# In the experts, the streamed weight columns and their sums run from last to first

## The edit

In the experts, `three` is given its streamed operand and its PSUM destination with the last dimension reversed. The stationary operand, the order of the matmuls, all waits, and all readers of the sums stay as they are. Column c of a block is still summed into column c of the bank.

```diff
@@ product
-                            ins = three(bank, xg_hi[:, k, :], xg_lo[:, k, :], hi[:, kk, :], lo[:, kk, :],
+                            ins = three(bank[:, ::-1], xg_hi[:, k, :], xg_lo[:, k, :], hi[:, kk, ::-1], lo[:, kk, ::-1],
                                         k == 0, k == KT - 1)
@@ down
-                                ins = three(ps[:, 5 + n, :], h_hi[j % 2][:, f, :], h_lo[j % 2][:, f, :], hi[:, m, ns],
-                                            lo[:, m, ns], j == 0 and f == 0, j == STEPS - 1 and f == 3)
+                                ins = three(ps[:, 5 + n, ::-1], h_hi[j % 2][:, f, :], h_lo[j % 2][:, f, :],
+                                            hi[:, m, ns][:, ::-1], lo[:, m, ns][:, ::-1], j == 0 and f == 0,
+                                            j == STEPS - 1 and f == 3)
@@ last_slot
-                            ins = three(ps[:, 5 + n, :], h_hi[j % 2][:, f, :], h_lo[j % 2][:, f, :], hi[:, m, ns],
-                                        lo[:, m, ns], False, m == 1)
+                            ins = three(ps[:, 5 + n, ::-1], h_hi[j % 2][:, f, :], h_lo[j % 2][:, f, :],
+                                        hi[:, m, ns][:, ::-1], lo[:, m, ns][:, ::-1], False, m == 1)
```

## What the kernel has to compute

```python
FFN_EXPERT, N_EXPERTS, TOP_K = 3584, 8, 2

def swiglu(h, w_gate, w_up, w_down):
    return (jax.nn.silu(h @ w_gate) * (h @ w_up)) @ w_down

def moe_swiglu(h, w_router, w_gate, w_up, w_down):
    logits = (x @ w_router).astype(jnp.float32)          # x: 256 rows of 1024
    top_logit, top_idx = lax.top_k(logits, TOP_K)
    gates = jax.nn.softmax(top_logit, axis=-1)
    ...                                                  # rows sorted by expert
    ys = lax.map(run, (xs, block_expert)).reshape(L, D)  # run = swiglu with that expert's weights
    out = jnp.zeros((T, D), h.dtype).at[rows_token].add(ys * rows_gate[:, None])
```

## Where the time went without the edit

| what | value |
|---|---|
| median of 3 executions | 1453.59 us (1450.02 to 1453.8) |
| the profiled execution, its span | 1451.5 us |
| PE busy | 1421.8 us, 98% of the span |
| PEld busy | 1206.2 us, 83% |
| DVE busy | 1115.6 us, 77% |
| ACT busy | 944.7 us, 65% |
| chain that ended last | PE 92%, DVE 3%, ACT 3%, DMA 1% |
| DMA | 446.72 MB, mean 308 GB/s |

### One profiled run, no edit

How to read it: one execution, slowest core, us unless ns; L and a number is a source line. 1 busy time by engine, 2 the same in 40 slices (tenths; PEclk the granted TensorE clock), 3 DMA queues, 4 the chain that set the end, 5 groups by cost and what they waited for, 6 DMA issues and landing times.

```text
span 1451.5 us, 19593 instructions
## 1 busy us (share of the span) xinstructions
PE 1421.8 (98%) x7384; PEld 1206.2 (83%) x7384; DVE 1115.6 (77%) x863; ACT 944.7 (65%) x866; POOL 52.8 (4%) x78
## 2 busy tenths in 40 slices
PE   8899999999999999999999999999999999999997
PEld 8787899998887888888888888888888888888886
DVE  4565544456775799898889889879888888987987
ACT  5654444434664877687677777767768768677774
POOL 1000100000000410000000000000000000000002
PEclk9999999999999999999999999999999999999999
DMA  9834675555531599999999999999999999999993
GB/s 273 273 122 130 229 259 175 182 196 189 189 117 58 171 400 394 394 397 395 393 363 394 398 348 392 398 348 391 395 393 347 396 394 344 393 398 354 396 397 136
DMA packets 205253, 446.72 MB, mean 308 GB/s; under 512 B 8448, under 2 KB 42400, under 8 KB 205200
## 3 DMA queue, kind: packets, MB, share of 16 engines
q1 hardware_dynamic: 200144, 428.34, 80.3%
q0 software_dynamic: 5056, 17.66, 3.7%
HBM read 432.86 MB, written 13.11 MB: 307 GB/s over the span
## 4 chain that ended last, share of the span: by engine, by line
PE 92%; DVE 3%; ACT 3%; DMA 1%; issue 0%; DVEq 0%; SPq 0%; ACTq 0%
PE ps L1680 29%; PE ps L1682 28%; PE ps L1681 28%; PE ps L2286 2%; DMA raw<-in_w_in_a_dram 1%; ACT w_hi L589 1%; DVE w_lo L1054 1%; PE ps L1795 1%; ACT sc L633 0%; PE ps L1706 0%; PE ps L1822 0%; PE ps L2280 0%; DVE small L1101 0%; DVE act_lo L1067 0%; DMA H<-in_mem_dram 0%
## 5 line engine op out<-in xcount | busy, mean ns | idle before, releaser
L1561 DVE TENSOR_TENSOR e_wlo<-raw,e_whi 128x2048 fp32r<-128x2048 f32 x336 | 752.4, 2284 | 101.8 <-ACT e_whi L973 101.8
L973 ACT ACTIVATE e_whi<-raw 128x2048 fp32r<-128x2048 f32 x336 | 622.8, 1915 | 51.9 <-PE ps L1682 24.7
L1680 PE MATMUL ps<-e_whi,act_hi 128*128 128x512 f32 x1344 | 529.4, 394 | 0.8 <-DVE act_lo L1519 0.8
L1682 PE MATMUL ps<-e_wlo,act_hi 128*128 128x512 f32 x1344 | 523.9, 390 | 0.0
L1681 PE MATMUL ps<-e_whi,act_lo 128*128 128x512 f32 x1344 | 523.3, 389 | 0.0
L1682 PEld LDWEIGHTS ps<-e_wlo,act_hi 128*128 128x128 f32 x1344 | 252.2, 188 | 53.5
L1680 PEld LDWEIGHTS ps<-e_whi,act_hi 128*128 128x128 f32 x1344 | 252.4, 188 | 51.8 <-DVE act_lo L1519 1.3
L1681 PEld LDWEIGHTS ps<-e_whi,act_lo 128*128 128x128 f32 x1344 | 252.5, 188 | 50.6
L1054 DVE TENSOR_TENSOR w_lo<-raw,w_hi 128x2048 fp32r<-128x2048 f32 (+3 forms) x69 | 148.7, 2167 | 123.1 <-ACT w_hi L589 122.7
L589 ACT ACTIVATE w_hi<-raw 128x2048 fp32r<-128x2048 f32 (+3 forms) x69 | 124.2, 1815 | 51.0 <-PE ps L1682 45.3
L978 ACT ACTIVATE act_hi<-ps 128x512 fp32r<-128x512 f32 x56 | 33.5, 598 | 155.6 <-PE ps L2286 155.6
(11 more groups left out here) (268 smaller groups left out, 974.7 us busy)
## 6 DMA issues: line engine op xcount, KB each, us to landing
raw<-in_w_exp_gate_dram SPq DMA_DIRECT2D x112, 1024.0 KB, 9.1
raw<-in_w_exp_up_dram SPq DMA_DIRECT2D x112, 1024.0 KB, 9.4
raw<-in_w_exp_down_dram SPq DMA_DIRECT2D x112, 1024.0 KB, 10.1
raw<-in_w_dense_gate_dram SPq DMA_DIRECT2D x11, 1024.0 KB, 5.3
raw<-in_w_dense_up_dram SPq DMA_DIRECT2D x11, 1024.0 KB, 5.7
raw<-in_w_dense_down_dram SPq DMA_DIRECT2D x11, 1024.0 KB, 6.4
raw<-in_w_out_dram SPq DMA_DIRECT2D x8, 1024.0 KB, 5.1
raw<-in_w_in_a_dram SPq DMA_DIRECT2D x7, 1024.0 KB, 12.0
```

The source lines that it names most:

```text
L973: nc.scalar.activation(e_whi[:, (s - NPRE) % E_SPLIT, :], raw[:, s % RAW, :], ACT.Copy)\
L1561: nc.vector.tensor_tensor(e_wlo[:, r, :], raw[:, s % RAW, :], e_whi[:, r, :].bitcast(F32), ALU.subtract).then_inc(lo_ready, 1)
L1680: nc.tensor.matmul(dst, l_hi, r_hi, start=start, stop=False)
L1682: return nc.tensor.matmul(dst, l_hi, r_lo, start=False, stop=stop)
```

## Measured

Slower: a run takes 1.6% more time than it did.

The kernel took 1476.28 us (median of 4 executions, 1475.84 to 1477.29) against 1452.75 us for the kernel before in the same comparison: ratio 1.0164, 95% interval [1.0152, 1.0176], 23.5 us more. The forecast was no change.

A forecast was written before the change was run, and what follows sets the result against it. The prediction took TensorE to bound the experts: 4,032 matmuls x 0.23 us = 927 us, some 64% of the span, unchanged by the edit. A difference of zero gave 1,453 us, range 1,446 to 1,463 us.

The forecast's parts named there:

- That TensorE sets the time in the experts, with the loads close behind: Windows from 900 to 1300 us: TensorE busy 200.00 of every 200 us, DMA share 1.01 to 1.02 at 379 to 385 GB/s.
- That the same instructions keep the same pace: Expert matmuls: only the address order changes, so 4,032 x 0.23 us stays, a difference of zero; the pace was assumed.
- slower a chance of 0.21: Whole kernel: slower by over 0.3%, chance 0.21; every per cent of expert matmul pace is 9.3 us or 0.64%.
- The pace of 0.23 us: Experts: one matmul of 512 columns every 0.23 us, read from the chain of waits; 4,032 take 927 us.
- The way to a faster kernel: Experts: fewer read clashes with writers quicken the pace, loads cap the gain at some 30 us; faster by over 0.3%: 0.09.
- The strongest way to slower: Experts: downward step halves operand read or sum's write rate; 0.46 us per matmul, 927 us more; slower by over 0.3%: 0.21.

## Looking back

### Why the forecast of no change was wrong

**The main cause.** With 512 columns per matmul, TensorE reads the streamed columns more slowly when it takes them from high to low addresses. With the read of the experts reversed alone the kernel took 1476.64 us, with the write reversed alone 1452.32 us, against 1452.46 us for the kernel before and 1476.28 us for the whole change. A matmul of 512 columns then starts every 233.3 ns instead of every 226.7 ns. The engine has under 1 us of idle time in the experts to absorb it. Over the 4,032 matmuls the distances between neighbours add up to 24.05 us more, for 23.5 us measured.

**That TensorE sets the time in the experts, with the loads close behind.** Right. From 900 to 1300 us TensorE is busy all the time in both kernels at a granted clock of 1.00, and DMA moved 379 to 385 GB/s before and 370 to 377 GB/s after. No new wait appeared.

**That the same instructions keep the same pace, so that 4,032 matmuls times the pace give a difference of zero.** This is the step that failed. The count of matmuls, columns and semaphores is the same, but the pace went from 226.7 to 233.3 ns with the order in which the streamed columns are read. The prediction said that this was an assumption and gave slower a chance of 0.21, but it put its forecast of 1,453 us and its range (1,446 to 1,463 us) around the assumption. It had itself worked out that each per cent of pace is worth 9.3 us; the pace moved by 2.9% (6.67 of 226.7 ns), and three per cent, some 28 us, lie outside that range.

**The pace of 0.23 us.** It was rounded. 226.7 and 233.3 ns both print as 0.23 us, so the product 4,032 x 0.23 = 927 us (914 us by the finer pace) was too coarse to show a change of 2.9% in the pace. Starts three matmuls apart (0.68 and 0.70 us) would have given the pace to a third of the last digit. They could not have told what a downward step costs.

**The way to a faster kernel.** The prediction held that the loads, at 379 to 385 GB/s against 395 at best, leave 3 to 4% of the stage, at most some 30 us. By its own 927 us that is 28 to 37 us. No order of 512 columns came out faster than the upward one, so nothing here tests this bound.

**The strongest way to slower: half the rate, 2,380 us.** The operand read was named as one of two places where it could go wrong, and that was right. The size was not: the downward read costs 16 cycles on 544 (at a granted clock of 1.00), not another 544. The other place that it named, the sum's write, costs nothing (ratio 0.9999, 95% interval [0.999, 1.0009]).

**What in the order counts.** With 512 columns per matmul, steady distances (the orders other than all upward and all downward were used for read and write alike; of the full reversal, the read alone paid):

| order in which the columns are streamed | from start to start |
|---|---|
| all upward | 226.7 ns |
| upper half first, upward inside | 226.7 ns |
| pieces of 4 upward, downward inside a piece | 226.8 ns |
| each half downward, lower half first | 233.3 ns |
| pieces of 4 from last to first, upward inside | 233.3 ns |
| all downward | 233.3 ns |

So it is not the sign of the step between neighbouring columns that costs. What costs is that successive pieces of 4 columns (16 bytes in each partition) lie at falling addresses. That 4 columns is the size that counts is not shown: a larger piece would fit as well, since between 4 and 256 columns no size was tried. The Trainium skill, page "SBUF — State Buffer", section "Door 1: The DMA port swizzle", states that SBUF has 16-byte cachelines and that crossing to a new line has a price while further hits on one run at full bandwidth. The runs agree as far as they show the order inside 16 bytes to be free (226.8 ns); that rising and falling line order differ in price (544 against 560 cycles) the page doesn't say. The Trainium skill, page "PSUM — Partial Sum Buffer", section "Specifications (TRN2)", gives 8-byte cachelines and says that any non-contiguous pattern slows matmuls significantly. Where its words are taken to cover them, the runs differ, and the runs decide: the downward write did not slow the matmuls (1452.32 us against 1452.46 us), and neither did the swapped halves (1452.1 us).

**Is it a clash with the writers of the buffers, and not the read itself?** The traces speak against it. The distance after the change is 232 to 235 ns in 3,822 of 3,968 cases whatever VectorE, ScalarE and the loads do meanwhile. And the dense layer's down product, with other buffers and a lighter load (196 GB/s on average from 110 to 340 us, and VectorE busy 51% of it), shows the same 0.70 us per three matmuls when its streamed weights are reversed. No run took the writers away, so this is argued and not tested by itself.

**What stays open.** How large the pieces are whose falling order costs (see above). Whether the 16 cycles are a fixed sum per matmul or grow with its columns. At 256 columns neither rule showed: the dense layer's products went from 119.6 to 118.4 ns when reversed (from a steady 120 ns to values between 115 and 123 ns), and in the experts' down product split into 256 columns the downward bank had 118.7 ns and the upward one 118.9 ns. At that width something else may set the pace and hide the read; no run here separates this. Why reading at falling addresses is slower is not shown either.

### What to carry to other kernels

When a kernel is bound by TensorE, the direction of the streamed operand is part of its cost: at 512 columns a downward stream took 2.9% longer per matmul. If something must be reversed, reverse the sums' write, which was free here. Two halves of 256 columns in swapped order, upward inside, were free too, but small blocks are not: pieces of 4 columns taken from last to first paid in full, although each stayed upward inside. Read the pace of a pipelined engine from starts several instructions apart, since one rounded length hides a per cent or two, and where the new access pattern stands in no row of the old profile, let the range cover the few per cent that it can cost.

### What was not expected of the hardware

- Falling order of 16-byte pieces (4 columns) in the streamed operand: 560 cycles instead of 544 for 512 columns at a granted clock of 1.00, in the experts and in the dense layer.
- The downward write of the sums is free: 1452.32 us against 1452.46 us.
- At 256 columns the downward stream is no slower on average: 118.4 ns against 119.6 ns in the dense layer. With those products reversed the kernel took 1450.6 us against 1452.46 us (95% interval of the ratio [0.9976, 0.9995]); where the difference comes from is not shown.
